# Weighted sums for four heads at a time, and the rows of x turned on TensorE, in a retention and short-convolution step

**Profile.** The page is one execution under the profiler, slowest core; times in us unless marked ns, Lnnn a source line. Parts: engine busy times, 40 slices in busy tenths (PEclk is TensorE's granted clock), DMA queues, the critical chain, the costliest instruction groups (busy, mean ns, idle before and its releaser), DMA issues.

```text
span 764.9 us, 10762 instructions; the slowest of 8 cores (753.3 to 764.9 us)
## 1 busy us (share of the span) xinstructions
PE 683.9 (89%) x3716; PEld 485.3 (63%) x3716; DVE 610.0 (80%) x889; ACT 487.3 (64%) x628; POOL 49.1 (6%) x42
## 2 busy tenths in 40 slices
PE   4689999999989999999989999887999997778776
PEld 4667866888855777867667897555655443333344
DVE  4648679686977986988987537898999998888975
ACT  4435586446766555777656527574988887878672
POOL 0000002100000430000320002100000000000000
PEclk9897999999998999999989999896999999999987
DMA  8999889979799998899997799999999999999991
GB/s 259 341 245 341 288 270 319 333 240 326 245 331 342 323 304 293 260 340 336 331 329 279 208 334 348 338 335 303 318 345 320 320 341 335 340 324 350 322 355 38
DMA packets 64312, 234.20 MB, mean 306 GB/s; under 512 B 7275, under 2 KB 7787, under 8 KB 63851
## 3 DMA queue, kind: packets, MB, share of 16 engines
q1 hardware_dynamic: 64115, 233.18, 92.2%
q10 hardware_dynamic: 144, 0.34, 0.1%
HBM read 228.42 MB, written 5.08 MB: 305 GB/s over the span
## 4 chain that ended last, share of the span: by engine, by line
PE 58%; DMA 21%; DVE 10%; issue 6%; ACT 2%; SPq 1%; POOL 1%; DVEq 0%; POOLq 0%; ACTq 0%
PE product L892 14%; PE product L883 14%; DMA w_raw<-w 11%; DVE w_lo L541 6%; PE keys L986 5%; DMA w_raw_rows<-w 5%; PE keys L930 3%; PE keys L931 3%; PE keys L936 3%; DMA w_raw_rotated<-w 2%; DMA w_raw_weighted<-w 2%; PE turned L957 2%; ACT w_hi L429 2%; PE product L1006 2%; PE turned L950 2%
## 5 line engine op out<-in xcount | busy, mean ns | idle before, releaser
L541 DVE TENSOR_TENSOR w_lo<-w_raw,w_hi 128x1024 fp32r<-128x1024 f32 x278 | 330.2, 1220 | 61.2 <-ACT w_hi L429 52.2
L429 ACT CAST w_hi<-w_raw 128x1024 fp32r<-128x1024 f32 x278 | 283.6, 1050 | 108.6 <-DMA w_raw<-w 46.5
L892 PE MATMUL product<-w_lo,x_own_split 128*84 128x512 f32 x448 | 150.2, 417 | 20.0 <-DVE w_lo L541 19.0
L883 PE MATMUL product<-w_hi,x_own_split 128*84 128x512 f32 x448 | 146.6, 409 | 6.2 <-ACT w_hi L429 4.4
L892 PEld LDWEIGHTS product<-w_lo,x_own_split 128*84 128x84 f32 x448 | 60.3, 154 | 88.7 <-DVE w_lo L541 69.9
L883 PEld LDWEIGHTS product<-w_hi,x_own_split 128*84 128x84 f32 x448 | 65.4, 155 | 39.6 <-ACT w_hi L429 8.7
L541 DVE TENSOR_TENSOR w_lo<-w_raw_rows,w_hi 128x1024 fp32r<-128x1024 f32 x66 | 79.2, 1220 | 9.4 <-ACT w_hi L429 9.3
L930 PE MATMUL keys<-x_keys_hi,w_hi 128*128 128x280 f32 x256 | 72.1, 309 | 16.3 <-DVE x_keys_lo L765 10.5
L429 ACT CAST w_hi<-w_raw_rows 128x1024 fp32r<-128x1024 f32 x66 | 67.7, 1047 | 15.8 <-DMA w_raw_rows<-w 15.8
L403 POOL TENSOR_TENSOR rstd<-var_eps,minus_half 42x1 f32<-42x1 f32 (+1 forms) x10 | 34.2, 3418 | 623.6 <-DVE var_eps L655 356.3
L931 PE MATMUL keys<-x_keys_lo,w_hi 128*128 128x280 f32 x256 | 70.9, 304 | 0.0
(11 more groups left out here) (130 smaller groups left out, 802.1 us busy)
## 6 DMA issues: line engine op xcount, KB each, us to landing
w_raw<-w SPq DMA_DIRECT2D x278, 512.0 KB, 9.9
w_raw_rows<-w SPq DMA_DIRECT2D x66, 512.0 KB, 17.9
w_raw_keys<-w SPq DMA_DIRECT2D x34, 512.0 KB, 10.8
w_raw_weighted<-w SPq DMA_DIRECT2D x27, 512.0 KB, 18.0
w_raw_rotated<-w SPq DMA_DIRECT2D x11, 512.0 KB, 17.9
state<-s_in SPq DMA_DIRECT2D x8, 512.0 KB, 8.5
s_out<-state SPq DMA_DIRECT2D x8, 512.0 KB, 10.1
x_keys_raw<-xk SPq DMA_DIRECT2D x4, 560.0 KB, 10.9
```

Of the source, the lines that this page charges most:

```text
L429: act.copy(w_hi[:, q % SPL, :], w_raw(q)).then_inc(w_h, 1)
L541: TT(w_lo[:, q % SPL, :], w_raw(q), f(w_hi[:, q % SPL, :]), ALU.subtract).then_inc(w_l, 1)
L883: x = mm(out, rows_of(k0 + k), wh[:, k, :], start=(k0 + k == 0), stop=False)
L892: x = mm(out, rows_of(k0 + k), wl[:, k, :], start=False, stop=(k0 + k == KPC * GROUP_CHUNKS[kind] - 1))
```

**Starting point.**

| | before |
|---|---|
| times of two runs | 766.86 and 784.92 us |
| the profiled execution | 767.09 us, its span 764.9 us |
| PE busy, DVE busy, ACT busy | 683.9 us (89%), 610.0 us (80%), 487.3 us (64%) |
| moved by DMA | 234.20 MB, 306 GB/s on average |
| weighted sums L986, matmul instructions | x384, 45.4 us busy |
| one product's row copied by ScalarE, L442 | 84x512, 582 ns |
| chain that ended last | PE 58%, DMA 21%, DVE 10%, issue 6% |

**Task.**

```python
def retention_chunk(q, k, v, S):
    ...
    out = (jnp.einsum('bhlm,bhmv->bhlv', scores, v)
           + jnp.einsum('bhld,bhdv->bhlv', q, S) * q_decay[:, :, None])
    S_new = S * s_decay[:, None, None] + jnp.einsum('bhmd,bhmv->bhdv', k * k_decay[:, :, None], v)
...
def retention_layer(h, pos, w_in, w_out, state):
    proj = h @ w_in                       # q, k: 8 heads x 256; v, g: 8 heads x 512
    ...                                   # rotary, retention, norm of each head
    return (jax.nn.silu(g) * yn) @ w_out, S_new
def conv_layer(h, w_in, conv_w, w_out, state):
    b_gate, c_gate, v, z = jnp.split(h @ w_in, 4, axis=-1)
    ...                                   # u = c * v, three taps
    return (jax.nn.silu(z) * b_gate * conv) @ w_out, new_state
# each layer: x <- layer_norm(alpha * x + mixer(x))
```

**Patch.** The masked scores, `a_v`, the decayed queries, the gates and the rows of the sample's keys get room for four heads. A w step handles 2 blocks of x for four heads (168 columns) instead of 4 blocks for two heads (84 columns); there are eight such steps for each of two groups of four heads. `x_rows` is no longer an input: in chunks 2 to 7 TensorE transposes the loaded x keys, and ScalarE copies them into `x_n`. The order of chunks is new. The raw buffers are 9 from the start, plus seven after the last w step, plus six.

```diff
-RAW, SPL = 8, 5
+RAW, SPL = 9, 5
 ROUND_ORDER = (
-    "KKKQQKQQGKKGsGGwGwGGwGwVVVVVVVV",
-    "QQKKQQKGsGGwGOOKOwOwGKGGGOOOOwVVVVVVVV",
-    "QQQKQOKsOGGGwGwOwOKOOKGGGGOOwVVVKVVVVV",
-    "QQQQGGsGGGwGGGOwOwOwOVVVVVVVVOOOOOOOOOOOO",
+    "KKQKQKQQQKKQsKQKQGGsGGwGwGwGGwGwGwGwGw",
+    "VKVVVVVVVGGGGQKQQQOOKOOVVVVVVVVOOKOOK",
+    "OOsOKOQQKQQOKOGGsGGOOwGwGwGwGGwGwGwGwVVVVVVVV",
+    "GGGGOOOOVVVVVVVVOOOOOOOOOOOO",
 )
+TURN_ROWS_AT = {n: (2 * (n - 2), 2 * (n - 2) + 1) for n in range(2, 2 + 2 * len(KEYS))}
-RAW_KEYS, RAW_ROWS, RAW_ROTATED, RAW_WEIGHTED = 1, len(KEYS) * D // PART, 1, 3
+RAW_ROWS, RAW_ROTATED, RAW_WEIGHTED = len(KEYS) * D // PART, 1, 6
...
-                if n == 7:
-                    for t, (k0, rows) in enumerate(KEYS):
-                        sp.dma_start(x_n[0:rows, t, :], x_rows[k0:k0 + rows, :]).then_inc(xn_in, 16)
-                hd = ended(V_END, n, -6)
+                hd = ended(V_END, n, -5)
...
+                if n - 2 in TURN_ROWS_AT:
+                    for g in TURN_ROWS_AT[n - 2]:
+                        c, t = divmod(g, len(KEYS))
+                        rows = KEYS[t][1]
+                        act.wait_ge(xn_done, g + 1)
+                        act.copy(x_n[0:rows, t, KPC * P * c:KPC * P * c + KPC * P], k_bank[g % 2][0:rows, :]).then_inc(xn_set, 1)
...
+            def turn_rows(g):
+                c, t = divmod(g, len(KEYS))
+                k0, rows = KEYS[t]
+                pe.wait_ge(con_in, 16)
+                if g >= 2:
+                    pe.wait_ge(xn_set, g - 1)
+                for k in range(KPC):
+                    x = pe.transpose(k_bank[g % 2][0:rows, P * k:P * k + P], xk_raw[:, c, k, k0:k0 + rows], ident)
+                x.then_inc(xn_done, 1)
...
             def weighted_inputs(r, b):
-                pe.wait_ge(xn_in, 16 * len(KEYS))
-                pe.wait_ge(sc_m, 2 * (r + 1))
+                pe.wait_ge(xn_set, 4 * len(KEYS))
+                pe.wait_ge(sc_m, 4 * (r + 1))
                 if b >= 2:
-                    pe.wait_ge(a_lo, 4 * r + b - 1)
+                    pe.wait_ge(a_lo, 8 * r + b - 1)
                 elif r and b == 0:
-                    pe.wait_ge(s_new, DKB * (PAIR * r - 1) + 1)
-                for kb in range(4 * b, 4 * b + 4):
-                    out = k_bank[b % 2][:, (kb % 4) * W2:(kb % 4) * W2 + W2]
+                    pe.wait_ge(s_new, DKB * (QUAD * r - 1) + 1)
+                for kb in range(2 * b, 2 * b + 2):
+                    out = k_bank[b % 2][:, (kb % 2) * W4:(kb % 2) * W4 + W4]
                     for t, (k0, rows) in enumerate(KEYS):
                         x = mm(out, x_n[0:rows, t, P * kb:P * kb + P], s_t[0:rows, t, :], start=(t == 0), stop=(t == len(KEYS) - 1))
                 x.then_inc(a_done, 1)
...
-    nc = bacc.Bacc("TRN2", target_bir_lowering=False, num_devices=CORES)
+    nc = bacc.Bacc("TRN2", target_bir_lowering=False, num_devices=CORES, dynamic_dma_scratch_size=1024)
```

More of the change, by code:

```diff
@@ L50 @@
 W2 = PAIR * NQ
+QUAD = 2 * PAIR
+W4 = QUAD * NQ
 KPC, COLS = 4, 512
@@ L108 @@
 GATE_HEAD_AT = [n + 1 for n in SPREAD_AT]
+SPREADS = [sum(m <= n for m in SPREAD_AT) for n in S_AT]
+KEY_ROWS = [sum(m + 4 <= n + 2 for m in S_AT) for n in V_END]
+assert not any(V_END[hd] + 2 <= n <= SPREAD_AT[hd] + 1 for hd in range(HEADS) for m in S_AT for n in range(m, m + 5))
+assert all(m + 5 <= n for m, n in zip(S_AT, S_AT[1:]))
 EVAC_AT = {PARTS * (END[m] + (1 if m == LAST_O else 2)): m for m in range(LAST_E)}
@@ L130 @@
 OWN_AT = CONV_0 + 8
-RAW_KEYS, RAW_ROWS, RAW_ROTATED, RAW_WEIGHTED = 1, len(KEYS) * D // PART, 1, 3
-KEYS_GONE, ROWS_GONE, WEIGHTED_GONE = (PARTS * n_ for n_ in (K_END[0] + 6, W_AT[-1] + 3, V_END[-1] + 11))
-MORE = {KEYS_GONE: RAW_KEYS, ROWS_GONE: RAW_ROWS + RAW_ROTATED, WEIGHTED_GONE: RAW_WEIGHTED}
+RAW_ROWS, RAW_ROTATED, RAW_WEIGHTED = len(KEYS) * D // PART, 1, 6
+ROWS_GONE, WEIGHTED_GONE = (PARTS * n_ for n_ in (W_AT[-1] + 3, V_END[-1] + 11))
+MORE = {ROWS_GONE: RAW_ROWS + RAW_ROTATED, WEIGHTED_GONE: RAW_WEIGHTED}
 SLOT, ring_, SLOTS = [], list(range(RAW)), RAW
@@ L170, in one, with hybrid_step @@
         return 1
-def hybrid_step(nc, w, xk, x_rows, xq_in, consts, s_in, y_t, s_own, s_out, cs_out):
+def hybrid_step(nc, w, xk, xq_in, consts, s_in, y_t, s_own, s_out, cs_out):
     ctx = ExitStack()
@@ L190, in hybrid_step @@
         k_t, k_pad = sb("k_rotated", [PAIR, DKB, NK]), sb("k_sample_padded", [PAIR, DKB, 2 * NV])
-        k_x = sb("k_sample_rows", [PAIR * DKB, P])
         t_sum = sb("turned_sum", [4, NQ])
-        q_t, q_dec = sb("q_rotated", [PAIR, DKB, NQ]), sb("q_decayed", [PAIR, DKB, DSEQ])
-        s_t = sb("scores_masked", [len(KEYS), W2])
+        q_t, q_dec = sb("q_rotated", [PAIR, DKB, NQ]), sb("q_decayed", [QUAD, DKB, DSEQ])
+        s_t = sb("scores_masked", [len(KEYS), W4])
         state = sb("state", [2, DKB, DV])
-        o_sb, o_sq = sb("retained", [2, DVB, NQ]), sb("retained_squared", [2, DVB, NQ])
+        o_sb, o_sq = sb("retained", [2, DVB, NQ]), sb("retained_squared", [DVB, NQ])
         var, root_, mhalf, diag = sb("var_eps", [2]), sb("rstd", [2]), sb("minus_half", [1]), sb("rstd_diagonal", [2, NQ])
@@ L205, in hybrid_step @@
         with ExitStack() as first:
-            a_v = sb("weighted_x_split", [KT, PAIR, 2 * NV], F32R, at=first)
+            a_v = sb("weighted_x_split", [KT, QUAD, 2 * NV], F32R, at=first)
         w_weighted, tap, sz = sb("w_raw_weighted", [RAW_WEIGHTED, PART]), sb("conv_taps", [WIDTH, NQ]), sb("silu_z", [NQ])
+        t_sb = sb("conv_proj", [4, NQ])
         with ExitStack() as first:
@@ L212, in hybrid_step @@
         p_sb = sb("product", [2, COLS])
-        gate, z = sb("gate_silu", [PAIR, DVB, NQ]), sb("gated_split", [2, PAIR * DVB, 2 * NQ], F32R)
+        gate, z = sb("gate_silu", [QUAD, DVB, NQ]), sb("gated_split", [2, PAIR * DVB, 2 * NQ], F32R)
         r1, q_tmp = sb("residual", [KT, NQ]), sb("q_tmp", [PAIR, NQ])
-        w_keys = sb("w_raw_keys", [RAW_KEYS, PART])
+        k_x = sb("k_sample_rows", [QUAD * DKB, P])
         with ExitStack() as first:
@@ L229, in hybrid_step @@
         u = sb("u", [KT, NQ + HALO])
-        t_sb, bz = sb("conv_proj", [4, NQ]), sb("b_silu_z", [NQ])
+        bz = sb("b_silu_z", [NQ])
         y_p = sb("conv_out_split", [KT, 2 * NOUT], F32R)
         cso = sb("conv_state_out", [KT, 2, HALO])
-        raw = [b[:, i, :] for b, n in ((w_first, RAW), (w_keys, RAW_KEYS), (w_rows, RAW_ROWS), (w_rotated, RAW_ROTATED),
+        raw = [b[:, i, :] for b, n in ((w_first, RAW), (w_rows, RAW_ROWS), (w_rotated, RAW_ROTATED),
                                        (w_weighted, RAW_WEIGHTED)) for i in range(n)]
@@ L285, in state_bank @@
             return k_bank[0] if hd % PAIR and b == 0 else p_bank[V_MOVING[hd] % 2]
-        con_in, xq_in_s, xn_in = sem("constants_in"), sem("x_own_in"), sem("x_rows_in")
+        con_in, xq_in_s, xn_done, xn_set = sem("constants_in"), sem("x_own_in"), sem("x_rows_turned"), sem("x_rows_set")
         xk_in = [sem(f"x_keys_in{c}") for c in range(4)]
@@ L337, in load_chunk @@
                     elif q >= ROWS_GONE:
-                        sp.wait_ge(a_done, 4 * ROUNDS)
+                        sp.wait_ge(a_done, 8 * ROUNDS // 2)
                         sp.wait_ge(k_rot, DKB * HEADS)
-                    elif q >= KEYS_GONE:
-                        sp.wait_ge(xk_l, 4)
                     sp.dma_start(w_raw(q), w[q]).then_inc(w_in[SLOT[q]], 16)
@@ L405, in root @@
                 pool.tensor_scalar(diag[0:n, slot, 0:n], ident[0:n, 0:n], r, float(D), ALU.mult, ALU.mult).then_inc(made, 1)
[L407 to L410, removed]
+            for n in range(CONV_0 + 4):
+                hd = ended(K_END, n, 4)
+                if hd is not None and hd % PAIR:
+                    pad_sample_keys(hd // PAIR)
+                hd = ended(V_END, n, 3)
+                if hd is not None:
                     root(NQ, hd % 2, g_ve, hd + 1, g_rs)
@@ L459, in _ @@
                     act.wait_ge(t_read, m + 1)
-                    if idx >= PAIR:
-                        act.wait_ge(z_set, idx - PAIR + 1)
-                    act.activation(gate[:, idx % PAIR, :, :], t_sum[:, :, :], ACT.Silu).then_inc(gate_set, 1)
+                    if idx >= QUAD:
+                        act.wait_ge(z_set, idx - QUAD + 1)
+                    act.activation(gate[:, idx % QUAD, :, :], t_sum[:, :, :], ACT.Silu).then_inc(gate_set, 1)
                 if n == CONV_0 + 1:
@@ L495, in _ @@
                 if w is not None:
-                    r, b = divmod(w, 4)
+                    r, b = divmod(w, 8)
                     if r:
[L498 to L501, removed]
+                        act.wait_ge(w_lu, PARTS * (V_END[QUAD * r - 1] + 1))
+                    act.wait_ge(a_done, 8 * r + b + 1)
+                    act.copy(a_v[:, 2 * b:2 * b + 2, :, 0:NQ],
+                             k_bank[b % 2][:, 0:2 * W4].rearrange("p (k e n) -> p k e n", k=2, e=QUAD)).then_inc(a_hi, 1)
+                if n - 2 in TURN_ROWS_AT:
```

(57 more changed lines are left out.)

**Outcome.** New time over old: 0.9888, so faster.

| | before | after |
|---|---|---|
| median of all runs | 779.58 us (10) | 759.46 us (11) |
| ratio after / before, 95% interval | | 0.9888 (0.986 to 0.9916) |
| profiled execution, span | 767.09, 764.9 us | 756.91, 754.7 us |
| PE, DVE, ACT busy | 683.9, 610.0, 487.3 us | 669.7, 611.8, 493.5 us |
| DMA | 234.20 MB | 231.89 MB |

The medians hold runs in which the cores of one die ran at a lower clock; the ratio compares undisturbed runs only. It is 1.1% or 8.6 us of 767 us: faster, and about half of the 17 us that were forecast.

A forecast was written before the change was run, and what follows sets the result against it. TensorE was taken to bound the kernel up to about 480 us, except the first 60 us, short of data. Sum: 767 - 15 (weighted sums) - 5 (start) + 3 (four heads' sums in one row) = 750 us, range 736 to 765.

The forecast's parts named there:

- Wider weighted sums: In the weighted sums, where TensorE bounds: half as many instructions, of 168 columns, take 27 us instead of 42, 15 us less.
- The start: First chunks: 2.3 MB of x by rows gone saves 7 us, 48 transposes run in idle TensorE time; 5 us kept.
- The price of grouping by four heads: At the weighted sums: four heads' sums standing in one row behind two sets of scores cost 3 us.
- The queue's wait for the last weighted sum: The 14.2 us wait moves 15 chunks forward, seven slots open before the own head, DMA can follow; nothing added.
- The convolution and the tail: From the convolution on, DMA and VectorE run level; the end moves only if transfers and compute before the first LayerNorm come earlier.

**Why the prediction was right in direction and wrong by half in size.**

The changed kernel is 1.1% faster (ratio 0.9888, interval 0.986 to 0.9916), 8.6 us, where 17 us were forecast. Two parts of the change gained, the wider sums and the load that is gone at the start; its new order of chunks, with four heads to a group, costs 12.1 us by itself, more than half of what they gain together (20.7 us), and that is the main cause of the small outcome.

**Wider weighted sums: right.** The forecast was that half as many matmuls of 168 columns take 27 us instead of 42 us, because 84 columns sit on a floor of 110 ns and 168 cost about 141 ns. Measured: 143 ns each, 27.3 us instead of 43.0 us. With the sums cut back to 84 columns and nothing else changed, the changed kernel's ratio to the kernel before rose from 0.9888 to 1.0118 (interval 1.0065 to 1.017), 17.6 us. So the saving reached the end in full. The Trainium skill ("TensorE: Matmul & The Clock Gate", section "LDWEIGHTS (loading the stationary operand)") puts a load of weights at its columns divided by 1.2, in ns, an estimated 107 ns for the 128 columns here, whatever the rows. The spacing of instructions in the trace comes near it, 102 ns at 42 moving columns and 110 ns at 84; the row of such a load is itself 187 to 193 ns long.

**The start: right, with a size that depends on the order.** The forecast was that 2.3 MB less to load saves 7 us, of which 5 us are kept because the 48 transposes run where TensorE was idle. TensorE lost 17.0 us before 60 us and loses 6.1 us now, 10.9 us less, against 5.2 us of transposes: a net 5.7 us. With x by rows loaded again and the rest of the change in place, the kernel took as long as before (ratio 1.000, interval 0.9963 to 1.0037), so the transposes are worth 8.6 us there, and TensorE lost 16.9 us before 60 us. The transposes are not free, they are paid for by idle time that the load had made. With the transposes and the ninth buffer alone put into the old kernel, 3.1 us were gained (ratio 0.9959, interval 0.992 to 0.9997): the time lost before 60 us fell by 6.4 us and work rose by 5.5 us. That the forecast of 5 us lies so near to 5.7 us is in part luck. It took the 21 us in which TensorE was idle as room for the transposes, and 10.4 us of them lay before its first matmul.

**The price of grouping by four heads: the step that failed.** The forecast set "3 us for four heads' sums standing in one row behind two sets of scores". With the new order, the groups of four and the nine buffers alone, x by rows loaded and the sums at 84 columns as in the old kernel, the kernel is 12.1 us slower than the old one (ratio 1.0158, interval 1.0095 to 1.0221): four times that. TensorE's lost time after 60 us went from 44.3 us to 57.1 us in the changed kernel, and this is the main cause of the shortfall. Had it been 3 us, the gain would have come to some 18 us (8.6 + 12.8 - 3), close to the forecast.

**The queue's wait for the last weighted sum: wrong sign.** The forecast was that seven buffers which open 15 chunks earlier, before the heavy chunks of the own head, let DMA follow, and it added nothing for that. The queue still stood 11.6 us for the last weighted sum, now in a stretch where TensorE had 25.5 of 26 us to do and DMA fell to a share of 0.76; the value chunks right behind it, light for TensorE, then ran short of weights (12.9 of 19 us busy, 45 matmuls). With the seven buffers joining the ring five chunks later and nothing else changed, DMA kept 0.98 there, 88 matmuls were issued in those 19 us, and the ratio to the old kernel, taken on another chip, was 0.9824 (interval 0.9793 to 0.9856) instead of 0.9888, another 4.9 us. That is the largest part of the 12.8 us that a run shows. The old kernel's queue stood 14.2 us at the same point and lost nothing by it: the own head's value chunks came next, and TensorE was busy for 29.8 of the 30 us from 420 us on, at a DMA share of 0.80.

**Where the rest of the 12.8 us lies** is seen in the traces and not settled by a run. Chunk by chunk, mean of eight cores: 5.5 us at the end of the first run of K chunks, before the second scores; 6.3 us in the first three O chunks behind the third run of value chunks, where one matmul waits 2.1 us for the norm's root, which takes GpSimd 4.9 us (the old order had 4.4 us in its corresponding place). My reading, which no run tests, is this. A light chunk (eight matmuls of 512 columns: all but the K chunks and the own head's value chunks) takes TensorE 8 x 0.232 = 1.9 us and VectorE 2 x 1.22 = 2.4 us of low splits, so a run of them without a K chunk or a weighted sum between ends in TensorE waiting; the longest such run ahead of the own head has 16 chunks in the new order, for 14 in the old. Moving the second scores of each four heads one chunk later gained nothing (the convolution began at 509.9 us, for 509.1 us): the wait only passed from the scores to the low splits. The same page of the Trainium skill, section "Step-by-step: what each phase is for", says that matmuls stay in program order and only weight loads are pulled ahead. The trace agrees: TensorE stood 3.1 us before the scores, although ScalarE had gone on with the high splits of the chunks behind them since 90.6 us. A further suspect is new in the changed kernel: its queue stands 24.3 us in all until a store of the state has finished. While it stood the longer of the two times, from 389 to 403 us, DMA kept a share of 1.00, so the trace does not show it starving the transfers; no run takes it out.

**The convolution and the tail** were forecast to follow the front end one for one. They did: 243.5 us and 243.6 us from the convolution's first matmul to the end.

**What to carry to other kernels.**

Price a new order by itself: sum the work of each engine per chunk in the order of the program, and look for runs in which the engine that is the bound has less to do than the ones that feed it; work that used to cover such a run is missed there when it is taken out or moved to the start. Where a ring grows into memory that is still in use, let the new buffers join only after the last reader is surely through, as the queue that stands for them (11.6 us here) holds up every chunk behind, and light chunks right behind it then run short. And a transfer at the start of a kernel that begins short of data can be worth replacing by work on the engine that is waiting for it.

**What the runs showed of the hardware that was not expected.**

A matmul instruction on plain float32 operands costs 102 ns at 42 columns, 110 ns at 84, 143 ns at 168 and 430 ns at 512 in this kernel, so doubling the columns from 84 cost 30%. On the rounded halves of the weights one of 512 columns costs 232 ns. A float32 transpose of 128 x 96 elements costs 109 ns. The granted clock followed the stalls: after the 11.6 us stand of the queue, with TensorE busy for 12.9 of 19 us, it was 0.89 over these 19 us, and 1.00 over the same stretch when the stand was gone and TensorE was busy for 17.7 us.
